# First rows and first weight halves in smaller pieces, the first norm's gain moved into the weight splits, small work moved later

**Trace summary.** One profiled execution on the slowest core, in us unless ns is written; L12 is line 12 of the kernel. 1 busy time (PEld: TensorE's weight loads), 2 busy tenths in 40 slices (PEclk: granted clock), 3 DMA queues, 4 the chain that ended last, 5 costly groups with the idle time before them and its releaser, 6 DMA issues.

```text
span 1115.7 us, 15646 instructions
## 1 busy us (share of the span) xinstructions
PE 1092.0 (98%) x6758; PEld 978.5 (88%) x6758; DVE 701.3 (63%) x666; ACT 517.7 (46%) x584; POOL 65.0 (6%) x116
## 2 busy tenths in 40 slices
PE   6999999999999999999999999999999998999998
PEld 4989899898989989998988898997888877898997
DVE  4656565487577667666546757667767477555543
ACT  5555554354444445334445453444564464453441
POOL 2200000000000000000001000001201010000000
PEclk9999999999999999999999999999999999999999
DMA  9835454446775765554545767576335373655531
GB/s 360 323 142 170 159 200 157 165 171 246 262 289 190 294 245 208 183 189 153 213 140 210 271 258 286 198 279 236 120 135 173 140 245 114 226 189 189 189 114 38
DMA packets 32356, 225.05 MB, mean 202 GB/s; under 512 B 3748, under 2 KB 4064, under 8 KB 7584
## 3 DMA queue, kind: packets, MB, share of 16 engines
q1 hardware_dynamic: 26640, 188.03, 46.8%
q0 software_dynamic: 5120, 34.85, 8.8%
q10 hardware_dynamic: 528, 1.16, 0.3%
HBM read 222.95 MB, written 1.08 MB: 201 GB/s over the span
## 4 chain that ended last, share of the span: by engine, by line
PE 92%; DVE 5%; ACT 1%; issue 1%; POOL 1%; DMA 0%; DVEq 0%; ACTq 0%; POOLq 0%
PE ps L485 46%; PE ps L470 38%; DVE lo L1540 1%; PE ps L545 1%; PE ps L723 1%; PE ps L744 1%; ACT hi L1062 1%; PE ps L898 0%; DMA h<-in_x 0%; PE ps L944 0%; DVE lo L1536 0%; DVE h L1577 0%; PE ps L877 0%; PE ps L668 0%; DVE work L1931 0%
## 5 line engine op out<-in xcount | busy, mean ns | idle before, releaser
L1540 DVE TENSOR_TENSOR lo<-raw,hi 128x2048 fp32r<-128x2048 f32 x171 | 390.9, 2289 | 180.4 <-ACT hi L1062 180.2
L1062 ACT ACTIVATE hi<-raw 128x2048 fp32r<-128x2048 f32 x171 | 326.8, 1913 | 299.4 <-PE ps L485 160.1
L470 PE MATMUL ps<-xt_hi,hi 128*128 128x256 f32 x1088 | 308.8, 284 | 0.0
L470 PE MATMUL ps<-xt_hi,lo 128*128 128x256 f32 x1088 | 307.9, 283 | 0.0
L470 PE MATMUL ps<-xt_lo,hi 128*128 128x256 f32 x1088 | 307.9, 283 | 0.0
L485 PE MATMUL ps<-hi,yt_hi 128*128 128x512 f32 x544 | 213.1, 392 | 2.8 <-DVE yt_lo L1829 1.4
L485 PE MATMUL ps<-lo,yt_hi 128*128 128x512 f32 x544 | 211.8, 389 | 0.0
L485 PE MATMUL ps<-hi,yt_lo 128*128 128x512 f32 x544 | 211.8, 389 | 0.0
L470 PEld LDWEIGHTS ps<-xt_hi,lo 128*128 128x128 f32 x1088 | 208.8, 192 | 0.8 <-issue 0.2
L470 PEld LDWEIGHTS ps<-xt_hi,hi 128*128 128x128 f32 x1088 | 208.8, 192 | 0.8 <-issue 0.2
L470 PEld LDWEIGHTS ps<-xt_lo,hi 128*128 128x128 f32 x1088 | 208.8, 192 | 0.0
(11 more groups left out here) (261 smaller groups left out, 1048.7 us busy)
## 6 DMA issues: line engine op xcount, KB each, us to landing
raw<-in_weights SPq DMA_DIRECT2D x176, 1024.0 KB, 5.0
work<-in_w_ada POOLq DMA_DIRECT2D x16, 1536.0 KB, 7.3
work<-in_gains POOLq DMA_DIRECT2D x6, 512.0 KB, 4.2
work<-mod_rows POOLq DMA_DIRECT2D x6, 512.0 KB, 7.3
h<-in_x SPq DMA_DIRECT2D x2, 512.0 KB, 6.2
work<-in_gains ACTq DMA_DIRECT2D x2, 512.0 KB, 7.1
work<-in_mem POOLq DMA_DIRECT2D x2, 512.0 KB, 9.2
work<-in_pool SPq DMA_DIRECT2D x1, 1024.0 KB, 16.1
```

What stands on the lines that cost most here:

```text
L470: mm = pe.matmul(o, ws[:, slot, k, j * P:(j + 1) * P], xs[:, c, :], start=(c == 0 and n == 0 and j % 2 == 0), stop=(c == KC - 1 and n == 2 ...
L1062: act.activation(hi[:, p % RING], raw[:, p % RING], ACT.Copy).then_inc(hi_ready, 1)
L1540: dve.tensor_tensor(lo[:, p % RING], raw[:, p % RING], hi[:, p % RING].bitcast(F32), ALU.subtract)\
```

**Timings so far.**

| | before |
|---|---|
| time, median of 3 runs | 1117.59 us |
| time of the profiled execution | 1117.57 us |
| its span | 1115.7 us |
| TensorE matmul busy | 1092.0 us (98%) |
| TensorE weight load busy | 978.5 us (88%) |
| VectorE busy | 701.3 us (63%) |
| ScalarE busy | 517.7 us (46%) |
| GpSimd busy | 65.0 us (6%) |
| mean DMA rate | 202 GB/s |
| mean granted TensorE clock | 0.998 |

**Task.**

```python
hn = rms_norm(x, norm_mix_g[0])            # x * rsqrt(mean(x*x) + eps) * g
proj = hn @ w_in                           # q, k, v, u: 512 columns each
a = softmax(q1 k1^T * scale + bias) - lam * softmax(q2 k2^T * scale + bias)
o = rms_norm(a @ v) * (1 - lambda_init)
y = multi_scale_pool(u, pool_w, pool_scale)   # window sums of u, then one small product a group
h = x + concat([o, y]) @ w_out
mem_n = rms_norm(mem, mem_norm_g)
h = h + cross_attention(rms_norm(h, g), mem_n, wq, wkv, wo)
h = h + relu(rms_norm(h, g) @ w1)**2 @ w2
```

**Modification.** The first row tile is loaded in two column halves. The first two weight halves are loaded and split in four pieces each. The gain of the first norm is no longer multiplied into the rows: it is loaded as 8 rows of 128, turned into a column per chunk (`gcol`), and multiplied into the weights of the four first units when they are split. Each of the first row tiles is scaled by its root in two column halves. The identity is issued by ScalarE, the bias tables by GpSimd, the memory rows by SyncE. The bias row product moves behind the first row tile of the first unit, the flipping product by half a weight half, the window sums into the unit `l0_v` and the products on them behind it. The small constants are prepared later on VectorE, and the pooled rows are split later.

```diff
-        sp.dma_start(h[:, 0, :], d["x"][0:P, :]).then_inc(loaded["x0"], 16)
-        sp.dma_start(ident[:, :], d["ident"]).then_inc(loaded["ident"], 16)
-        sp.dma_start(h[:, 1, :], d["x"][P:S, :]).then_inc(loaded["x1"], 16)
+        sp.dma_start(h[:, 0, 0:NB], d["x"][0:P, 0:NB]).then_inc(loaded["x0a"], 16)
+        sp.dma_start(h[:, 0, NB:D], d["x"][0:P, NB:D]).then_inc(loaded["x0b"], 16)
         for p, (u, b) in enumerate(ORDER):
+            if p < 2:
+                for k in range(HC):
+                    sp.dma_start(raw[:, p, k], d["weights"][2 * u + b, :, k])\
+                        .then_inc(loaded["wv"[p] + str(k)], 16)
+                if p == 0:
+                    sp.dma_start(h[:, 1, :], d["x"][P:S, :]).then_inc(loaded["x1"], 16)
+                continue
+            if p == 4:
+                for t in range(T):
+                    sp.dma_start(mem_rows[:, t, :], d["mem"][t * P:(t + 1) * P, :]).then_inc(loaded["mem"], 16)
...
 # ScalarE
+        def first_hi(p, k):
+            act.wait_ge(loaded["wv"[p] + str(k)], 16)
+            if p == 0 and k == 0:
+                act.wait_ge(*read("gcol"))
+            act.activation(hi[:, p, k], raw[:, p, k], ACT.Copy, scale=gcol[:, HC * p + k:HC * p + k + 1]).then_inc(hi_ready, 1)
...
-        act.dma_start(gain, d["gains"][0:1, :].to_broadcast((P, D))).then_inc(loaded["gain_mix0"], 16)
-        act.dma_start(flip_m, d["flip"]).then_inc(loaded["rel"], 16)
-        act.dma_start(bucket_m[0:BUCKETS, :], d["bucket"]).then_inc(loaded["rel"], 16)
-        act.dma_start(rel[0:BUCKETS, :], d["rel_bias"]).then_inc(loaded["rel"], 16)
-        for t in range(T):
-            act.wait_ge(loaded[f"x{t}"], 16)
-            for b in range(2):
-                sum_squares("mix0", t, b, h[:, t, :])
+        act.dma_start(gain[0:KC, 0:P], d["gains"][0:1, :].rearrange("a (k p) -> (a k) p", k=KC))\
+            .then_inc(loaded["gain_mix0"], 16)
+        act.dma_start(ident[:, :], d["ident"]).then_inc(loaded["ident"], 16)
+        for b in range(2):
+            act.wait_ge(loaded["x0" + "ab"[b]], 16)
+            sum_squares("mix0", 0, b, h[:, 0, :])
+        first_hi(0, 0)
+        first_hi(0, 1)
         turned_hi_part("mix0", 0, 0, xt_hi)
         hi_half(0)
         turned_hi_part("mix0", 0, 1, xt_hi)
+        act.wait_ge(loaded["x1"], 16)
+        for b in range(2):
+            sum_squares("mix0", 1, b, h[:, 1, :])
+        hi_half(1)
+        turned_hi_parts("mix0", 1, xt_hi)
+        hi_half(2)
         act.wait_ge(*fill("bias_row"))
         act.activation(bias_row[0:4, :], bank("bias_row")[0:4, 0:384], ACT.Copy).then_inc(*free("bias_row"))
...
 # VectorE
+        def first_lo(p, k):
+            dve.wait_ge(hi_ready, HC * p + k + 1)
+            dve.scalar_tensor_tensor(lo[:, p, k], raw[:, p, k], gcol[:, HC * p + k:HC * p + k + 1], hi[:, p, k].bitcast(F32),
+                                     ALU.mult, ALU.subtract).then_inc(lo_ready, 1)
...
-        scaled_row("mix0", 0, h)
+        dve.wait_ge(*fill("gcol"))
+        dve.tensor_copy(gcol[:, :], bank("gcol")[:, 0:KC]).then_inc(*free("gcol"))
+        dve.wait_ge(*read("gcol"))
+        def first_row(t):
+            c = stat_tiles.index(("mix0", t))
+            dve.wait_ge(*rstd_done.at(("mix0", t)))
+            for b in range(2):
+                blk = slice(b * NB, (b + 1) * NB)
+                dve.tensor_scalar(hn[:, t, blk], h[:, t, blk], rstd[:, c:c + 1], None, ALU.mult)\
+                    .then_inc(*first_rows[t].up(b))
+        first_row(0)
+        first_lo(0, 0)
+        first_lo(0, 1)
         turned_lo_part("mix0", 0, 0, xt_lo, xt_hi)
         lo_half(0)
         turned_lo_part("mix0", 0, 1, xt_lo, xt_hi)
-        scaled_row("mix0", 1, h)
+        first_lo(1, 0)
+        first_row(1)
         lo_half(1)
         turned_lo_parts("mix0", 1, xt_lo, xt_hi)
...
 # TensorE
+        def turn_second():
+            transposes("mix0", 1)
+            first_lo(HC + 2)()
+
         pe.wait_ge(loaded["ident"], 16)
+        pe.wait_ge(loaded["gain_mix0"], 16)
+        o = claim(2, "gcol")
+        filled_by(pe.transpose(o[:, 0:KC], gain[0:KC, 0:P], ident[0:KC, 0:KC]), "gcol")
         transposes("mix0", 0)
-        bias_rows()
         unit_x(UNIT["l0_u"], XT, (0, 1), "mix0",
-               {**{(0, 0, k): first_lo(k) for k in range(HC)}, (0, 1, 2): lambda: transposes("mix0", 1)})
+               {**{(0, b, k): first_lo(HC * b + k) for b in range(2) for k in range(HC)},
+                (0, 1, 2): turn_second, (1, 0): bias_rows})
         unit_w(UNIT["l0_q"], XT, (2, 3))
-        unit_w(UNIT["l0_k"], XT, (0, 1), hooks={(1, 0): bias_turned})
-        pe.wait_ge(loaded["pool"], 32)
-        evicted(UNIT["l0_u"])
-        for g in range(4):
-            ...
+        unit_w(UNIT["l0_k"], XT, (0, 1), hooks={(1, 2): bias_turned})
+        def window_sums():
+            ...
         unit_x(UNIT["l0_v"], XT, (2, 3),
-               hooks={(0, 1): turn("mem")[0], (1, 0): turn("mem")[1], (1, 1): pooled})
+               hooks={(0, 1): turn("mem")[0], (1, 0): turn("mem")[1], (1, 1): window_sums})
+        pooled()
...
 # GpSimd
+        gp.dma_start(flip_m, d["flip"]).then_inc(loaded["rel"], 16)
+        gp.dma_start(bucket_m[0:BUCKETS, :], d["bucket"]).then_inc(loaded["rel"], 16)
+        gp.dma_start(rel[0:BUCKETS, :], d["rel_bias"]).then_inc(loaded["rel"], 16)
...
-        for t in range(T):
-            gp.dma_start(mem_rows[:, t, :], d["mem"][t * P:(t + 1) * P, :]).then_inc(loaded["mem"], 16)
```

More of the change, by code:

```diff
@@ L205, in program @@
     fin = sb("fin", [P, 8])
+    gcol = sb("gcol", [P, KC])
     gk, b_col = sb("gk", [P, 1]), sb("b_col", [P, 1])
@@ L234, in flat, with row_gain @@
         return ap.rearrange("p a b -> p (a b)")
+    def row_gain(name, n):
+        return gcol[:, n:n + 1] if name == "mix0" else col(name, n)
     def col(name, n=0):
@@ L244, in program @@
     mem_rows = w(7168, T, D)
-    u_nat, pool_y, lam_in = w(2048, T, NB), w(5120, 4, S), w(2048, 4, 64)
+    u_nat, pool_y, lam_in = w(2048, T, NB), w(5120, 4, S), w(1024, 4, 64)
     pool_w, pool_m = w(4608, 4, P), w(5120, T, 4, S)
@@ L305, in program @@
     ada_landed, ada_used = sem("ada_landed"), sem("ada_used")
-    loads = (["x0", "x1", "ident", "mem", "consts", "rel", "lam", "pool", "flipped", "c", "ff", "const2", "decay",
+    loads = (["x0a", "x0b", "x1", "w0", "w1", "w2", "w3", "v0", "v1", "v2", "v3", "ident", "mem", "consts", "rel", "lam", "pool", "flipped", "c", "ff", "const2", "decay",
               "scale_m", "shift_m", "gate_m", "scale_f", "shift_f", "gate_f"]
@@ L322, in program @@
     rstd_done = signal("rstd_done", ROOT_ORDER)
-    normed = signal("normed", [x for x in norm_tiles if x[0] != "mix2"])
+    normed = signal("normed", [x for x in norm_tiles if x[0] != "mix2" and x[0] != "mix0"])
     turned_hi = signal("transposed_hi", [(n, t, j) for n, t in norm_tiles for j in range(2)])
@@ L412, in turn_bank, with halves_done @@
         return 4 + 2 * (T - 1 - t) + j
+    first_rows = [signal(f"first_rows{t}", range(2)) for t in range(T)]
+    ROW_GAINS = {POS[UNIT["out2"] + a, b]: ("retg" if b else "foxg", 0) for a in range(2) for b in range(2)}
+    for _u in ("l0_u", "l0_q", "l0_k", "l0_v"):
+        for b in range(2):
+            ROW_GAINS[POS[UNIT[_u], b]] = ("mix0", HC * b)
+    def halves_done(p):
+        return HC * (p + 1) if p < 2 else 2 * HC + p - 1
     block = ctx.enter_context(nc.Block())
@@ L444, in need @@
         def need(u, b):
-            pe.wait_ge(lo_ready, POS[(u, b)] + HC)
+            pe.wait_ge(lo_ready, halves_done(POS[(u, b)]))
         def wait_all(waits):
@@ L496, in unit_x @@
                         hooks[t, b]()
-                    if u > 0 or t > 0 or b > 0:
+                    if u > 0 or t > 0:
                         need(u, b)
@@ L538, in transposes @@
         def transposes(n, t):
-            pe.wait_ge(*normed.at((n, t)))
+            first = n == "mix0"
+            if not first:
+                pe.wait_ge(*normed.at((n, t)))
             for j in range(2):
+                if first:
+                    pe.wait_ge(*first_rows[t].at(j))
                 o = claim(turn_bank(t, j), (n, t, j))
@@ L606, in bias_rows @@
             pe.wait_ge(loaded["rel"], 48)
-            o = claim(4, "bias_row")
+            o = claim(6, "bias_row")
             filled_by(pe.matmul(o[0:4, 0:384], rel[0:BUCKETS, :], bucket_m[0:BUCKETS, :], start=True, stop=True),
@@ L619, in first_lo @@
             return lambda: pe.wait_ge(lo_ready, k + 1)
+        def turn_second():
+            transposes("mix0", 1)
+            first_lo(HC + 2)()
         pe.wait_ge(loaded["ident"], 16)
+        pe.wait_ge(loaded["gain_mix0"], 16)
+        o = claim(2, "gcol")
+        filled_by(pe.transpose(o[:, 0:KC], gain[0:KC, 0:P], ident[0:KC, 0:KC]), "gcol")
         transposes("mix0", 0)
-        bias_rows()
         unit_x(UNIT["l0_u"], XT, (0, 1), "mix0",
```

(103 more changed lines are left out.)

2 lines of the change are left out of this document (removed).

**Forecast.** The prediction took TensorE, busy for 98% of the span, to bound the kernel. It summed 3.3 (earlier first projection) + 0.9 (second weight half) - 0.5 (bias product) = 3.7 us, giving 1114.0 us, range 1111.6 to 1116.9.

**After the run.** New time over old: 0.998, so close to no change.

The changed kernel takes 1114.91 us (median of 20 runs, 1114.09 to 1116.76) beside 1117.42 us for the kernel before (20 runs, 1115.75 to 1119.05). The ratio is 0.998 with a 95% interval of 0.9974 to 0.9987: faster by 2.5 us. The spans of the two profiled executions, 1115.7 and 1113.1 us, differ by 2.6 us.

The account below looks back on a forecast made before the run.

Parts of the forecast that it names:

- Where the gain lies: In the first 130 us: all that can be won is about 11 us of opening plus the hole before the first projection matmul.
- the moves further on: Behind the opening: window sums, pooled products, memory rows and small tables change order, not amount, and were given nothing.
- First projection matmul near 9.8 us: In the opening: earlier rows, scaling by halves and overlapped weight splits together start it 3.3 us earlier than 13.11 us.
- earlier rows: First row tile: two 256 KB loads and no broadcast gain row start the scaling near 7.0 us, 1.4 us earlier.
- the scaling by halves: First row tile: scaled by halves without the gain, so the first transposes come 0.7 us or more earlier again.
- 0.9 us from the wait for the second weight half: TensorE's 1.0 us wait for that half's low part: loading it in pieces takes most away, 0.9 in the sum.
- 0.5 us for the bias product: Bias product moved from a hole to between two row tiles of TensorE's stream: about 0.5 us lost.
- The way to slower, late flipped rows: Bias row some 5 us later; flipped rows or memory rows holding TensorE 7 us give 1121 us; slower had chance 0.07.
- The overlap that gave nothing: In the opening: ScalarE and VectorE split two weight pieces during the row transposes, part of the 3.3 us (1.2 us).
- the larger chance (0.56): Whole kernel: chance of faster by over 0.3% (over 3.4 us), beside 0.37 for within 0.3% and 0.07 for slower.

**Why the prediction was right in its time and wrong in three of its terms.**

The prediction was 1114.0 us within 1111.6 to 1116.9, faster by 3.7 us; measured are 1114.91 us and 2.5 us, a ratio of 0.998 (0.9974 to 0.9987). The main cause of the outcome is that the first projection matmul starts earlier, at 9.88 us instead of 13.11, in a kernel in which TensorE then runs almost without a wait; a hole of 1.2 us behind the first weight half closes too, 0.87 us goes to a longer run of slow matmuls and 0.89 us to the bias product: 3.23 + 1.21 - 0.87 - 0.89 = 2.68 us at the start of the second unit, and 2.6 us at the end of the span.

- **Where the gain lies: right.** It was said that all gain lies in the opening and that the moves further on are worth nothing. From the second unit to the end the two kernels take 1087.5 and 1087.6 us.
- **First projection matmul near 9.8 us: right in sum, by luck, and wrong in its parts.** The prediction added 1.4 us for earlier rows and 0.7 us for the scaling by halves, which leaves 1.2 us of its 3.3 us for weight pieces split while the rows are transposed. Measured are 2.4 us for the start of the scaling, 0.9 us for what follows until the first transpose, and nothing (3.30 us ahead at the transposes, 3.23 us at the matmul) for the last. The step that failed is this last one: the weight pieces had not landed in time. Rows that come earlier made the weights the last to arrive; the chain begins with a weight piece that landed at 7.70 us. With the split of the second piece moved behind the rows the first matmul still started at 9.82 us, now behind the first piece.
- **Which load mattered.** The removed 512 KB load of the broadcast gain is worth about half of the outcome: put back into the changed kernel on a queue where nothing the opening needs stands behind it, it costs 1.3 us of time, and the first projection started at 11.70 us instead of 9.88 (such positions scatter by about 1 us). Loading the first row tile in halves is worth nothing measurable: in one piece the kernel takes 1114.89 us. No run took the load out of the kernel before by itself. How the rest divides between pieces and order of the weights was not isolated.
- **0.9 us from the wait for the second weight half: the hole did close, and was larger (1.21 us), but the sum left out the pace.** The first matmuls run 0.427 us apart, the spacing also seen where the granted clock is at its lower level, until 16.3 us before the change and 15.2 us after it. Starting them 3.2 us earlier brought the turn to 0.23 us forward by 1.1 us only, and 0.87 us were lost. That earlier work of TensorE bears on it is shown: with extra transposes ahead of the first projection, the first one already ran at the fast pace, and the way to the second unit was 1.1 us shorter.
- **0.5 us for the bias product: undersized.** Moved from the hole ahead of the first projection into TensorE's stream, its two matmuls took 0.73 us there and the stretch around them grew by 0.89 us. With the product put back into the hole, the way from the first projection to the second unit is 0.88 us shorter, and at the same mean granted clock (0.998) the kernel takes 1113.86 us instead of 1114.91.
- **The way to slower, late flipped rows: did not happen.** The bias row came 6.7 us later instead of 5, but the flipped rows landed by about 39 us, as said, and their product began at 45.68 us.

The overlap that gave nothing (1.2 us) was made up by rows that came 1.2 us earlier than estimated, and the cost of the pace, which was left out, and the undersized bias product make the gain smaller than forecast. So the time fell into the range with less credit to its steps than it seems. The gain is 0.2%, while the larger chance (0.56) had been given to more than 0.3%.

**What to carry to other kernels.**

In an opening, ask which of all the loads lands last once the one that lands last today is faster: here the rows gave way to the weights, and a load that nothing computes with (a 512 KB row broadcast to all partitions) cost 1.3 us when it was put back. Work that sits in a hole can be free there and costs its full time once moved into the stream (here 0.9 us). Count the first matmuls at their slow spacing: here a start 3.2 us earlier ended the slow spacing only 1.1 us earlier.

**What the runs showed of the hardware.**

- The turn from 0.427 to 0.23 us between matmuls came 3.2 us behind the first projection matmul in the kernel before, 5.3 us in the changed one and 5.3 us with the bias product in the hole, while the granted clock in the rows read 1.00 all along; with twelve extra transposes of 128 columns around those of the rows, from 5.1 to 8.9 us, the first projection, at 10.45 us, already ran at the fast spacing. The spacing of starts, not the clock column, shows the pace of an opening.
- Behind a stretch in which TensorE is half idle, at about 780 us, the granted clock fell to a mean of 0.57 over 4 us in the changed kernel and stayed at 1.00 in one experiment with the same wait of 1.95 us, which is worth 1.4 us of the span: more than most of the edits tried here. In 25 executions of the kernel before, the medians at a mean clock of 1.000, 0.998 and 0.996 are 1116.32, 1117.72 and 1118.95 us.
- The same 256 KB weight piece landed at between 6.6 and 7.8 us in four kernels whose loads are the same, so that one profile places the first matmul to about 1 us only.
